# Weight chunks of 2048 columns split in one piece, low part written over the raw chunk, and buffer slots given out by when they come free

### What is the reference?

```python
h = rmsnorm(x, norm1_g)
u = h @ w_in                                   # 2048 x 5120
a_out = conformer_conv_group(u[..., :2*CONV_CH], ...)      # GLU, DWConv31, LayerNorm, swish
b_out = dilated_attention_group(u[..., 2*CONV_CH:], ...)   # 8 heads, three dilations
x = x + concat([a_out, b_out]) @ w_out         # 2048 x 2048
h2 = rmsnorm(x, norm2_g)
u = depthwise_conv_seq(h2 @ w_up, ffn_dw_w, ffn_dw_b)      # 2048 x 11264, three taps
x = x + (silu(u[..., :F]) * u[..., F:]) @ w_down           # 5632 x 2048
```

### What does the change do?

A chunk is split in one piece of 2048 columns (the first and the last chunk still in halves). The high parts lie in a ring of three whole chunks. The low part is written over the raw chunk, so a slot is free only when TensorE has finished the chunk, and no longer when it has been split. The memory of the old low ring and of part of the high ring holds two more base slots, 6 in all. The list that fixed the order of the slots is replaced by a plan: for each chunk in turn the slot that comes free first, counted in matmul passes. TensorE waits for the whole chunk to be split before its first unit.

```diff
-LEAD = 4
-SPLITS = 5
+LEAD = 2
+RING = LEAD + 1
 WARM_UP = 4
-BASE_SLOTS = 4
+BASE_SLOTS = 6
 TOKEN_SLOTS = 7
...
-SLOT_ORDER = [0, 1, 2, 4, 5, S_CONV, 3, S_KEY_ROWS, 6, 7, 8, 9, S_KEY_HIGH, S_KEY_LOW, 10]
-LATER_ORDER = SLOT_ORDER[0:3] + [S_QUERIES] + SLOT_ORDER[3:] + [S_MIX]
+def split_parts(c):
+    return ((0, HALF), (HALF, 2 * HALF)) if c in (0, CHUNKS - 1) else ((0, 2 * HALF),)
+def parts_before(c):
+    return c + (c > 0)
+def parts_for_unit(u):
+    c = u // 2
+    return parts_before(c) + 1 + (u % 2 if len(split_parts(c)) > 1 else 0)
+def passes(stage):
+    return {"k": 48, "v": 48, "down": 8}.get(stage, 12)
 def slot_plan():
-    used, last, plan = [0] * SLOTS, {}, []
+    plan = chunk_plan()
+    ends = [0]
+    for stage, *_ in plan:
+        ends.append(ends[-1] + passes(stage))
+    free = {slot: 0 for slot in range(BASE_SLOTS)}
+    for n in range(TOKEN_SLOTS):
+        free[S_TOKENS + n] = ends[C_OUT - DT // KC + n // 2 + 1]
+    free |= {S_CONV: ends[38], S_KEY_ROWS: ends[38], S_KEY_HIGH: ends[40], S_KEY_LOW: ends[40],
+             S_QUERIES: ends[42], S_MIX: ends[C_FFN]}
+    fills, held, out = [0] * SLOTS, {}, []
     for c in range(CHUNKS):
-        if c < C_OUT:
-            slot = c % BASE_SLOTS
-        elif c < C_OUT + len(SLOT_ORDER):
-            slot = SLOT_ORDER[c - C_OUT]
-        else:
-            slot = LATER_ORDER[(c - C_OUT - len(SLOT_ORDER)) % len(LATER_ORDER)]
-        used[slot] += 1
-        plan.append((slot, used[slot], last.get(slot)))
-        last[slot] = c
-    return plan
+        slot = min(free, key=lambda k: (free[k], k))
+        fills[slot] += 1
+        out.append((slot, fills[slot], held.get(slot)))
+        held[slot] = c
+        free[slot] = ends[c + 1]
+    return out
...
             return end
 
         for slot in range(BASE_SLOTS):
             o = place_slot(slot, o)
-        w_high, o = place("w_high", [P, SPLITS, HALF], F32R, o)
-        w_low, o = place("w_low", [P, SPLITS, HALF], F32R, o)
+        w_high, o = place("w_high", [P, RING, KC * NCOL], F32R, o)
...
                 if before is not None:
 
-                    sp.wait_ge(w_low_ready, 2 * before + 2)
+                    sp.wait_ge(unit_done, 2 * before + 2)
                 elif S_TOKENS <= slot < S_TOKENS + TOKEN_SLOTS:
...
-            def split_high(u):
-                if u >= UNITS:
+            def split_high(c, parts=(0, 1)):
+                if c >= CHUNKS:
                     return
-                c, half = u // 2, u % 2
-                if u == 0:
-                    act.wait_ge(first_in, 16)
-                elif u == UNITS - 2:
-                    act.wait_ge(last_in, 16)
-                elif half == 0 or c in (0, CHUNKS - 1):
-                    act.wait_ge(w_arrived[slots[c][0]], 16 * slots[c][1])
-                if u >= SPLITS:
-                    act.wait_ge(unit_done, u - SPLITS + 1)
-                activate(w_high[:, u % SPLITS, :], raw(c)[:, HALF * half:HALF * (half + 1)], ACT.Copy
-                         ).then_inc(w_high_ready, 1)
+                slot, fill, _ = slots[c]
+                for n, (at, end) in enumerate(split_parts(c)):
+                    if n not in parts:
+                        continue
+                    if c == 0 and n == 0:
+                        act.wait_ge(first_in, 16)
+                    elif c == CHUNKS - 1 and n == 0:
+                        act.wait_ge(last_in, 16)
+                    else:
+                        act.wait_ge(w_arrived[slot], 16 * fill)
+                    if c >= RING:
+                        act.wait_ge(unit_done, 2 * (c - RING) + 2)
+                    activate(w_high[:, c % RING, at:end], raw(c)[:, at:end], ACT.Copy).then_inc(w_high_ready, 1)
...
-                split_high(u + LEAD)
+                if u % 2 == 0:
+                    split_high(u // 2 + LEAD)
...
-            def split_low(u):
-                if u >= UNITS:
+            def split_low(c, parts=(0, 1)):
+                if c >= CHUNKS:
                     return
-                half = u % 2
-                dve.wait_ge(w_high_ready, u + 1)
-                v.tensor_tensor(w_low[:, u % SPLITS, :], raw(u // 2)[:, HALF * half:HALF * (half + 1)],
-                                w_high[:, u % SPLITS, :].bitcast(F32), ALU.subtract).then_inc(w_low_ready, 1)
+                for n, (at, end) in enumerate(split_parts(c)):
+                    if n not in parts:
+                        continue
+                    dve.wait_ge(w_high_ready, parts_before(c) + n + 1)
+                    v.tensor_tensor(low(c)[:, at:end], raw(c)[:, at:end], w_high[:, c % RING, at:end].bitcast(F32),
+                                    ALU.subtract).then_inc(w_low_ready, 1)
...
+            def weights(u, j):
+                c, at = u // 2, HALF * (u % 2) + NCOL * j
+                return w_high[:, c % RING, at:at + NCOL], low(c)[:, at:at + NCOL]
             def multiply(u, bank, high, low, first, last):
                 for j in range(KC // 2):
-                    wh, wl = (w[:, u % SPLITS, NCOL * j:NCOL * (j + 1)] for w in (w_high, w_low))
+                    wh, wl = weights(u, j)
                     mm(bank, high(j), wh, start=first and j == 0, stop=False)
                     mm(bank, high(j), wl, start=False, stop=False)
...
-                pe.wait_ge(w_low_ready, u + 1)
+                pe.wait_ge(w_low_ready, parts_for_unit(u))
```

More of the change, by code:

```diff
@@ L214, in hybrid_encoder_layer @@
         slot_bytes = 4 * KC * NCOL
-        raw_slots = {}
+        raw_slots, low_slots = {}, {}
         def place_slot(slot, offset):
             raw_slots[slot], end = place(f"w_raw{slot}", [P, KC * NCOL], F32, offset)
+            low_slots[slot], end = place(f"w_low{slot}", [P, KC * NCOL], F32R, offset)
             return end
@@ L305, in raw, with low @@
             return raw_slots[slots[c][0]]
+        def low(c):
+            return low_slots[slots[c][0]]
         def tiles(bank, width):
@@ L442, in _ @@
             sp.dma_start(par[:, P_G2:], params[:, P_G2:]).then_inc(params_in, 16)
+            last_token_slot = min(c for c in range(CHUNKS) if slots[c][0] == S_TOKENS + TOKEN_SLOTS - 1)
             for c in range(7, CHUNKS):
                 fetch(c)
-                if c == C_OUT + SLOT_ORDER.index(S_TOKENS + TOKEN_SLOTS - 1):
+                if c == last_token_slot:
                     sp.dma_start(res[0:QROWS, :], x_rows).then_inc(res_in, 16)
@@ L580, in _ @@
             x_high(0)
-            split_high(0)
+            split_high(0, (0,))
             x_high(1)
-            for u in range(1, LEAD):
-                split_high(u)
+            split_high(0, (1,))
+            split_high(1)
             for u in range(UNITS):
@@ L880, in _ @@
                 if pair == 0:
-                    split_low(0)
-            for u in range(1, LEAD):
-                split_low(u)
+                    split_low(0, (0,))
+            split_low(0, (1,))
+            split_low(1)
             for u in range(UNITS):
@@ L890, in _ @@
                         x_low(2 * pair + 1)
-                split_low(u + LEAD)
+                if u % 2 == 0:
+                    split_low(u // 2 + LEAD)
                 if u in X_SUM:
@@ L1236, in _ @@
                     for j in range(KC // 2):
[L1237 to L1240, removed]
+                        for part, w in enumerate(weights(u, j)):
+                            done = mm(acc[:, n, :], hid[:, i % 2, half + j, :], w,
+                                      start=i == 0 and half + j == 0 and part == 0,
+                                      stop=i == GROUPS - 1 and half + j == KC - 1 and part == 1)
                 done.then_inc(unit_done, 1)
```

### What did one profiled run look like?

The page is one execution under the profiler, slowest core; times in us unless marked ns, Lnnn a source line. Parts: engine busy times, 40 slices in busy tenths (PEclk is TensorE's granted clock), DMA queues, the critical chain, the costliest instruction groups (busy, mean ns, idle before and its releaser), DMA issues.

```text
span 732.1 us, 8452 instructions; the slowest of 8 cores (715.1 to 732.1 us)
## 1 busy us (share of the span) xinstructions
PE 693.4 (95%) x3002; PEld 471.6 (64%) x3002; DVE 598.4 (82%) x845; ACT 554.6 (76%) x873; POOL 0.2 (0%) x4
## 2 busy tenths in 40 slices
PE   6999999999999999999998999999998888889887
PEld 4777778877777888765555666666655555545554
DVE  4769558878887754589989999999988888888996
ACT  4863466778776664577998999999977888778875
POOL 0000000000000000000000000000000000000000
PEclk9888788888999999999999999999999999999989
DMA  8994444463643367999999999999999999999993
GB/s 227 322 339 159 154 173 172 173 227 118 224 178 136 139 217 258 319 346 345 341 343 331 341 342 341 338 334 344 341 333 346 329 345 341 340 342 325 347 340 131
DMA packets 29383, 203.91 MB, mean 279 GB/s; under 512 B 3419, under 2 KB 3419, under 8 KB 5467
## 3 DMA queue, kind: packets, MB, share of 16 engines
q1 hardware_dynamic: 29341, 203.37, 81.6%
HBM read 202.83 MB, written 0.52 MB: 278 GB/s over the span
## 4 chain that ended last, share of the span: by engine, by line
PE 43%; DMA 28%; DVE 19%; ACT 6%; issue 3%; SPq 1%; ACTq 0%; DVEq 0%
DMA w_raw<-w_up_dram 18%; DVE w_low L726 14%; PE acc L1022 8%; PE acc L1024 8%; PE acc L1023 8%; DMA w_raw<-w_in_dram 5%; DMA w_raw<-w_down_dram 4%; PE side L1022 4%; PE side L1024 4%; PE side L1023 4%; ACT w_high L459 4%; PE acc L1238 2%; DVE x_sums L896 1%; DVE up_conv L865 1%; ACT up_conv L459 1%
## 5 line engine op out<-in xcount | busy, mean ns | idle before, releaser
L726 DVE TENSOR_TENSOR w_low<-w_raw,w_high 128x1024 fp32r<-128x1024 f32 x376 | 444.4, 1221 | 98.3 <-ACT w_high L459 95.9
L459 ACT ACTIVATE w_high<-w_raw 128x1024 fp32r<-128x1024 f32 x376 | 385.8, 1061 | 113.1 <-PE acc L1024 45.3
L1022 PE MATMUL side<-w_high,h_high 128*66 128x512 f32 (+1 forms) x448 | 181.4, 405 | 11.1 <-DVE w_low L726 10.9
L1023 PE MATMUL side<-w_low,h_high 128*66 128x512 f32 (+1 forms) x448 | 178.8, 399 | 0.0
L1024 PE MATMUL side<-w_high,h_low 128*66 128x512 f32 (+1 forms) x448 | 178.6, 399 | 0.0
L1022 PE MATMUL acc<-w_high,h_high 128*128 128x512 f32 x256 | 107.5, 420 | 5.0 <-DVE w_low L726 5.0
L1024 PE MATMUL acc<-w_high,h_low 128*128 128x512 f32 x256 | 106.3, 415 | 0.0
L1023 PE MATMUL acc<-w_low,h_high 128*128 128x512 f32 x256 | 106.2, 415 | 0.0
L1022 PEld LDWEIGHTS side<-w_high,h_high 128*66 128x66 f32 (+1 forms) x448 | 64.3, 144 | 62.2 <-DVE w_low L726 27.2
L1024 PEld LDWEIGHTS side<-w_high,h_low 128*66 128x66 f32 (+1 forms) x448 | 64.3, 144 | 41.4
L1023 PEld LDWEIGHTS side<-w_low,h_high 128*66 128x66 f32 (+1 forms) x448 | 64.4, 144 | 35.7
(11 more groups left out here) (125 smaller groups left out, 478.2 us busy)
## 6 DMA issues: line engine op xcount, KB each, us to landing
w_raw<-w_up_dram SPq DMA_DIRECT2D x88, 1024.0 KB, 32.3
w_raw<-w_down_dram SPq DMA_DIRECT2D x43, 1024.0 KB, 32.5
w_raw<-w_in_dram SPq DMA_DIRECT2D x39, 1024.0 KB, 6.5
w_raw<-w_out_dram SPq DMA_DIRECT2D x16, 1024.0 KB, 8.3
x_raw<-x_t_dram SPq DMA_DIRECT2D x8, 512.0 KB, 16.2
w_raw<-w_in_dram SPq DMA_DIRECT2D x2, 512.0 KB, 8.2
w_raw<-w_down_dram SPq DMA_DIRECT2D x2, 512.0 KB, 30.6
constants<-consts_dram SPq DMA_DIRECT2D x1, 610.5 KB, 16.3
```

The costliest lines, as they stand in the source:

```text
L459: return nc.scalar.activation(*args, **kwargs)
L726: v.tensor_tensor(w_low[:, u % SPLITS, :], raw(u // 2)[:, HALF * half:HALF * (half + 1)], w_high[:, u % SPLITS, :].bitcast(F32), ALU.subtr ...
L1022: mm(bank, high(j), wh, start=first and j == 0, stop=False)
L1023: mm(bank, high(j), wl, start=False, stop=False)
```

### How fast was the old version?

| | |
|---|---|
| time, median of 3 runs | 724.65 us (724.18 to 724.98) |
| profiled execution, span of its slowest core (6) | 732.1 us; fastest core (3) 715.1 us |
| core 1 of the same execution | 724.2 us |
| TensorE busy | 693.4 us (95%) |
| VectorE busy | 598.4 us (82%) |
| ScalarE busy | 554.6 us (76%) |
| DMA | 203.91 MB, mean 279 GB/s over the span |

### What was expected?

TensorE was taken to pace up to about 288 us, then DMA at 341 GB/s. Slots +3, splits 0, stalls +1, tail +0.8 and start -2 gave +2.8 us, shaded to +2: 726.6 us, range 720.5 to 733.0.

### What happened to the run time?

The kernel now needs 1.8% more time.

The changed kernel takes 736.22 us (735.85 to 737.00, 4 runs); the kernel before took 724.41 us (723.47 to 724.98, 4 runs). The ratio on record is 1.0176, with a 95% interval of 1.0161 to 1.0191, and the two medians give 1.0163: slower by about 12 us. In the profiled execution the cores span 729.4 to 734.3 us. Core 1 took 724.2 us before and 732.8 us after.

A forecast was written before the change was run, and what follows sets the result against it.

The forecast's parts named there:

- The direction: Whole kernel: slower, 726.6 us, with chances of 0.48 slower, 0.22 within 0.2% and 0.30 faster.
- The slots: Fetches at the v chunks: released together or up to half a v chunk later, one chunk fewer allowed, +3 us.
- The rival of a busier queue and a faster kernel: During the 65 us of w_out fetches: two chunks more in at 288 us, time 718.5 us; chance of faster 0.30.
- Neither engine sets the end where DMA is full, so I count 0: Splits on ScalarE and VectorE: cheaper by 0.5 us a chunk together, but counted as 0 in the time.
- The stalls: TensorE's wait for a chunk's first unit: just inside two short chunks (4.6 us), so some small stalls, +1 us.
- the tail behind the last weights: End of the kernel: the longer wait for the first unit adds +0.8 us.
- The latency of a piece: Splitting ahead of TensorE: the wait for the first unit grows from 2.28 to 4.06 us.
- The gain at the start: Start of the kernel: the first x tiles no longer queue behind chunk 4's slot, about -2 us.
- the 0.5 us forecast: Splits of 2048 columns: about 1.83 us on ScalarE and 2.23 on VectorE, 0.5 us less a chunk for both together.

### Why was the prediction too low?

The main cause of the slowdown is that the pieces are too long for the lead, the two chunks by which the splitting runs ahead of TensorE. Side by side on one chip the changed kernel took 737.36 us, the same kernel with the chunks split, issued and given back by halves again 732.00 us, and the kernel before 727.69 us: 5.4 of 9.7 us. A feed-forward group of 12 chunks (4 of gate, 4 of value, 4 of w_down) took 33.79 us in the first of these and 30.86 us in the second, the pace of before (30.88 us). With the pieces alone halved, and everything else as changed, it took 30.89 us, and with whole pieces split three chunks ahead 31.62 us. How the 5.4 us divide between the length of the pieces and their issue by chunks is not shown: with the length alone undone the ratio to the kernel before was 1.0079, with both undone 1.0045, and the intervals touch.

**The direction, right.** The prediction said slower, 726.6 us in a range up to 733.0; 736.22 us were measured. Its direction came from the slots, which are the smaller part of the loss. Two parts of its sum have to be looked at apart.

**The slots, right in kind and near in size.** A slot is now free only when TensorE has finished its chunk. The prediction said that fetches at the v chunks are therefore released together or later, one chunk fewer before the last v chunk ends, +3 us. With the old splitting put back and the new slots kept, the kernel was slower than before by 0.45% on one chip and 0.58% on another, 3.3 and 4.2 us. The queue shows the mechanism: from 241 to 289 us core 1 issued six w_out fetches and then, from 263.12 us, seven; after the change three (from 245.74 us), and ten only from 263.84 us on. When the last v chunk ended, 13 w_out fetches had been issued instead of 14, as forecast. The rival of a busier queue and a faster kernel fell with it: from 240 to 300 us core 1 moved 241 GB/s, where it had moved 255. In the first 300 us it moved 216 GB/s before and 213 after, so 0.9 MB less, or 2.6 us at 340 GB/s. These runs keep all of the change but the splitting, so the 3 to 4 us are put down to the slots by the trace, not by a run that changes the slots alone.

**"Neither engine sets the end where DMA is full, so I count 0": the step that failed.** The prediction let the splits cost nothing wherever the DMA share is 1.00. That share shows only that the transfers never pause, not that TensorE waits for them. Before the change, TensorE used a group of chunks in 30.88 us, which the transfers bring in some 37 us (12 of 3.08 us). It lived on its stock until about 490 to 520 us, and only then did the transfers set the pace (the next group took 37.1 us). After the change the group took 33.78 us, still shorter than 37, but the feed-forward part also began 7 us later (the first value stage ended at 370.12 instead of 363.15 us), and TensorE never caught up: on core 1 no split of w_up or w_down waited for a transfer, where ScalarE had waited 38.5 us for them (25.2 for w_up and 13.3 for w_down). Two paces ran side by side, and the change swapped which one ended last: the transfers of core 1 ended about 2 us later (DMA's share was down to 0.27 from 708 to 710 us before, and to 0.41 from 710 to 712 us after), the core itself 8.6 us later.

**The stalls, mis-sized.** The prediction gave +1 us to stalls of TensorE and +0.8 us to the tail behind the last weights. Measured were 2.9 us more for a group, and side by side the last matmuls started 3.5 us later than with the splitting by halves, though the last weights had landed in the same two microseconds. The latency of a piece was forecast well: 4.06 us until the first unit can start, against 1.92 + 2.29 = 4.21 us for the whole pieces. What was left out is the other work that stands in the same queues. The chain of core 1 in one group after the change:

```profile
478.00 1.90 ACT w_high L485
479.90 0.28 ACT up_conv L485
...
481.86 1.81 ACT w_high L485
...
483.70 2.29 DVE w_low L757
485.99 0.78 DVE up_conv L896 x4
...
487.25 0.42 DVE gated L1034
487.68 2.21 DVE w_low L757
489.89 0.04 issue
489.94 0.45 PE side L1059
```

From 478.0 to 489.9 us two pieces and the taps follow one another on ScalarE, then a piece, the taps and the gating on VectorE, then another piece, and only then TensorE may start its unit. For 11.9 us the chain runs through the two splitting engines alone; the lead of two chunks covers 24 matmuls, which start 0.23 us apart, 5.5 us (the prediction had 0.19 us and 4.6 us, from a stretch that holds shorter matmuls too). A whole piece lets nothing past it, and its first half is of no use until the second is done. With the same whole pieces split three chunks ahead, groups took 31.62 us: it is the lead that is short, not the pieces that are slow.

The 7 us by which the feed-forward part begins later are of the same kind. After the w_out chunks VectorE adds the product to the residual rows, and TensorE waits for that with its transposes. The timeline of VectorE on core 1 after the change, then TensorE's first transposes before and after:

```profile
332.61 2.29 DVE L757 TENSOR_TENSOR w_low<-w_raw,w_high 128x2048 fp32r<-128x2048 f32 x1 [0.47 <-ACT w_high L485]
334.81 0.68 DVE L1006 TENSOR_TENSOR residual_rows<-residual_rows,acc 66x512 f32<-66x512 f32 x1
```

```profile
332.85 0.46 PE L1030 MATMUL turn<-constants,residual_rows 66*128 66x66 f32 x4 [0.32 <-DVE residual_rows L974]
```

```profile
335.55 0.47 PE L1067 MATMUL turn<-constants,residual_rows 66*128 66x66 f32 x4 [2.24 <-DVE residual_rows L1006]
```

The last matmul of the product ended at about 333.3 us, but a piece had begun at 332.61 us; TensorE stood still for 2.24 us, where it had stood for 0.32 us before. Over the four such additions TensorE fell back from 0.8 to 5.4 us (the fourth transposes at 348.41 instead of 343.01 us). With all of the change but the splitting, side by side on one chip, the first value stage of core 1 ended at 361.89 us, where it ended at 371.99 us with whole pieces.

**The gain at the start, -2 us, did not come.** The prediction expected the first x tiles earlier. The transposes that need all x tiles were at 78.05 us instead of 77.57, and 206 GB/s moved in the first 240 us of core 1 in both.

The Trainium skill, Perfetto Trace Analysis, section Optimizing Scalar/DVE Operations, gives both sides: larger operations can help "if the engine is saturated", and "If Scalar/Vector aren't saturated, but are causing bubbles on other engines, breaking up instructions may allow work to be completed sooner." The first rule spoke for the change, since before it VectorE was busy 30.2 to 30.5 us of a group's 30.88, and yet the time went up. With the second rule the trace agrees: after the change VectorE was busy 30.2 and ScalarE 27.8 of 33.8 us, TensorE stood still 2.7 us a group, and halving the pieces gave 2.9 us a group back. The Trainium skill, VectorE: DVE Perf Modes, section The TRN2 errata, has a fixed cost per instruction, and for an fp32 add of two tensors 2291 ns at 2048 elements. The trace agrees: the whole pieces, a subtraction, took 2289 ns. Two halves took 1221 ns each. Over all 188 chunks (376 halves before) VectorE's busy time with the splits fell by 16.3 us and ScalarE's by 30.4, so 0.25 us a chunk for both, half of the 0.5 us forecast. The saving was real, and bought no time.

### What carries over to other kernels?

A DMA share of 1.00 does not say that the transfers set the end: look for the time from which the consumer really waits for a landing, and compare the pace of the engines until then with the pace of the transfers. When pieces are merged to save fixed cost, count the lead in time, not in pieces: the chain of a piece through all engines, with the side work that stands in their queues, has to fit into what the last engine does meanwhile. And a buffer that is written in place is held until its last reader, so moving its release is a change to the transfers, to be priced apart from the saving.

### What was not expected of the hardware?

TensorE's granted clock fell right behind the idle moments. From 330 to 340 us TensorE of core 1 was busy 7.76 of 10 us (9.44 before the change), and from 340 to 350 us it was granted 0.83 (1.00 before); the timeline after the change has matmuls starting 0.43 us apart, the lower level of 1.2 GHz, where they start 0.23 us apart at 2.4 GHz:

```profile
345.11 0.63 PE L1059 MATMUL side<-w_high,h_high 128*66 128x512 f32 x1
345.54 0.63 PE L1060 MATMUL side<-w_low,h_high 128*66 128x512 f32 x1
...
347.94 0.39 PE L1060 MATMUL side<-w_low,h_high 128*66 128x512 f32 x1
348.17 0.39 PE L1061 MATMUL side<-w_high,h_low 128*66 128x512 f32 x1
```

Eight such steps cost about 1.6 us (8 x 0.2). And a single base slot of 1 MB less, together with splits three chunks ahead in the whole kernel, took the first stage (80 to 160 us) from 185 to 127 GB/s and the kernel to 764.70 us; no run parts the two.
